# Nine instead of seven units of cached values on GpSimd, and later page requests on SyncE

### What does this kernel compute?

```python
v_past = cache_v[l][page_table].reshape(b_s, n_past, FOX_H, FOX_HD)
p = jax.nn.softmax(jnp.concatenate([s_past, s_new], axis=-1), axis=-1)
o = einsum('bhqk,bkhd->bqhd', p[..., :P], v_past) + einsum('bhqk,bkhd->bqhd', p[..., P:], v)
```

### Which lines change?

GpSimd works units 1, 2, 3, 5, 6, 7, 9, 10 and 13; TensorE keeps 0, 4, 8, 11, 12, 14 and 15. Where GpSimd has both halves of a sequence (units 2 and 3, 6 and 7), the second half adds all four of its products to the row that the first began: eight operations; the other seven units have seven. There are still seven rows. TensorE's units get a list of their own chunk numbers, and so do the requests, in place of the rules of three. v_add waits for six GpSimd units ahead of unit 8 and for all nine ahead of unit 15. What was set by V_AT[15] moves with it: from 200 to 202.

```diff
-V_AT = [155 + 3 * u for u in range(16)]
-V_SCALED = [1, 3, 5, 7, 9, 11, 13]
+V_SCALED = [1, 2, 3, 5, 6, 7, 9, 10, 13]
+V_AT = {0: 155, 4: 167, 8: 183, 11: 192, 12: 196, 14: 200, 15: 202}
+V_LOAD = [152, 155, 162, 164, 169, 173, 174, 179, 184, 188, 190, 194, 198, 199, 203, 205]
...
-                    if n == load_at(V_AT, u) + first // 2:
+                    if n == V_LOAD[u] + first // 2:
                         load_values(u, first)
...
-            b = u // 2
+            b, half = u // 2, u % 2
             pool.wait_ge(sem(f"kv{u % 2}"), 64 * (8 + u // 2 + 1))
...
-            if b == 4:
+            if u == 9:
                 pool.wait_ge(sem("v_added"), 1)
...
-                at = 32 * (8 * b + 4 + j) + b
+                at = 32 * (8 * b + 4 * half + j) + b
                 values = kv[:, u % 2, j, 0:MIX]
-                scaled = out if j == 0 else values
+                first = j == 0 and (half == 0 or u - 1 not in V_SCALED)
+                scaled = out if first else values
...
-                if j:
+                if not first:
                     then(pool.tensor_tensor(out, out, values, ALU.add))
...
-            pe.wait_ge(sem("v_scaled"), end)
+            pe.wait_ge(sem("v_scaled"), len([u for u in V_SCALED if u // 2 < end]))
...
-            if u in V_SCALED:
-                return
...
-                while units[1] < 16 and V_AT[units[1]] < done[0]:
-                    v_unit(units[1])
-                    units[1] += 1
+                for u, n in V_AT.items():
+                    if n + 1 == done[0]:
+                        v_unit(u)
```

More of the change, by code:

```diff
@@ L895, in v_fold @@
             ins.then_inc(sem("made"), 1)
-        units = [0, 0]
+        units = [0]
         def until(upto):
```

### What does the profiler show before the change?

The page is one execution under the profiler, slowest core; times in us unless marked ns, Lnnn a source line. Parts: engine busy times, 40 slices in busy tenths (PEclk is TensorE's granted clock), DMA queues, the critical chain, the costliest instruction groups (busy, mean ns, idle before and its releaser), DMA issues.

```text
span 1723.9 us, 33330 instructions
## 1 busy us (share of the span) xinstructions
PE 1699.3 (99%) x13788; PEld 1648.4 (96%) x13788; DVE 1077.7 (63%) x1263; ACT 798.8 (46%) x895; POOL 142.4 (8%) x148
## 2 busy tenths in 40 slices
PE   9999999999999999999999999999999999999995
PEld 8999888899999999999999999999999999999995
DVE  7888787756557666455587784444444444454655
ACT  5654544556544444444454554444444444333433
POOL 8200000000012555000000000000000000000000
PEclk9999999999999999999999999999999999999998
DMA  8565567776657877666555556555555555555651
GB/s 263 150 209 159 148 203 245 225 235 209 213 153 238 282 252 250 189 179 183 179 176 183 173 170 192 178 180 181 182 179 178 180 182 182 181 178 169 194 175 73
DMA packets 309126, 329.75 MB, mean 191 GB/s; under 512 B 12175, under 2 KB 289939, under 8 KB 308756
## 3 DMA queue, kind: packets, MB, share of 16 engines
q1 hardware_dynamic: 307612, 326.59, 61.7%
q10 hardware_dynamic: 1400, 1.54, 0.2%
HBM read 322.31 MB, written 5.77 MB: 190 GB/s over the span
## 4 chain that ended last, share of the span: by engine, by line
PE 96%; DVE 2%; DMA 1%; issue 0%; ACT 0%; ACTq 0%; SPq 0%; DVEq 0%
PE ps L778 15%; PE ps L779 15%; PE ps L1155 15%; PE ps L1156 15%; PE ps L780 15%; PE ps L1154 15%; PE ps L848 1%; PE ps L1027 1%; DMA w_in_ring<-in_w_in 1%; PE ps L827 0%; PE ps L883 0%; PE ps L816 0%; PE ps L801 0%; DVE w_split L1624 0%; PE ps L794 0%
## 5 line engine op out<-in xcount | busy, mean ns | idle before, releaser
L2310 DVE TENSOR_TENSOR w_lo<-w_raw,w_hi 128x1024 fp32r<-128x1024 f32 x264 | 322.8, 1225 | 326.0 <-ACT w_hi L1512 323.0
L1624 DVE TENSOR_TENSOR w_split<-w_in_ring,w_split 128x1024 fp32r<-128x1024 f32 x276 | 352.6, 1283 | 238.7 <-ACT w_split L1216 229.0
L778 PE MATMUL ps<-xh,w_split 128*128 128x264 f32 x1680 | 482.2, 287 | 1.7 <-DVE w_split L1624 1.7
L1512 ACT ACTIVATE w_hi<-w_raw 128x1024 fp32r<-128x1024 f32 x264 | 279.4, 1060 | 440.0 <-PE ps L1156 435.2
L779 PE MATMUL ps<-xl,w_split 128*128 128x264 f32 x1680 | 478.2, 285 | 0.0
L780 PE MATMUL ps<-xh,w_split 128*128 128x264 f32 x1680 | 476.7, 284 | 0.0
L1216 ACT ACTIVATE w_split<-w_in_ring 128x1024 fp32r<-128x1024 f32 x276 | 291.1, 1059 | 361.7 <-DMA w_in_ring<-in_w_in 268.1
L778 PEld LDWEIGHTS ps<-xh,w_split 128*128 128x128 f32 x1680 | 316.0, 188 | 20.2 <-issue 14.6
L1155 PE MATMUL ps<-x1l,w_hi 128*128 128x264 f32 x1152 | 327.8, 285 | 0.0
L1156 PE MATMUL ps<-x1h,w_lo 128*128 128x264 f32 x1152 | 327.0, 284 | 0.0
L1154 PE MATMUL ps<-x1h,w_hi 128*128 128x264 f32 x1152 | 326.0, 283 | 0.0
(11 more groups left out here) (473 smaller groups left out, 2138.8 us busy)
## 6 DMA issues: line engine op xcount, KB each, us to landing
w_in_ring<-in_w_in SPq DMA_DIRECT2D x210, 512.0 KB, 3.8
w_raw<-in_w_ffn_up SPq DMA_DIRECT2D x176, 512.0 KB, 3.5
w_raw<-in_w_ffn_down SPq DMA_DIRECT2D x88, 512.0 KB, 3.4
kv<-in_cache_k SPq DMA_DIRECT2D x64, 258.0 KB, 3.8
w_in_ring<-in_w_branch SPq DMA_DIRECT2D x32, 512.0 KB, 4.3
kv<-in_cache_v SPq DMA_DIRECT2D x64, 256.0 KB, 3.8
w_in_ring<-in_w_out SPq DMA_DIRECT2D x32, 512.0 KB, 3.4
x_t<-in_x SPq DMA_DIRECT2D x8, 264.0 KB, 6.6
```

What stands on the lines that cost most here:

```text
L778: nc.tensor.matmul(out, w_split[:, slot, 0, c], right_h[:, k, :], start=first, stop=False)
L1512: A_(w_hi[:, n % RING2, :], raw[:, n % RING2, :], ACT.Copy).then_inc(sem("hi2"), 1)
L1624: V.tensor_tensor(w_split[:, slot, 1, :], w_in_ring[:, slot, 1, :], w_split[:, slot, 0, :], ALU.subtract).then_inc(sem("lo_done"), 1)
L2310: V.tensor_tensor(w_lo[:, n % RING2, :], raw[:, n % RING2, :], w_hi[:, n % RING2, :], ALU.subtract).then_inc(sem("lo2"), 1)
```

### How long did it take before?

| | us |
|---|---|
| median of 3 runs (1726.18 to 1727.52) | 1726.88 |
| the profiled execution | 1725.65 |
| its span | 1723.9 |
| TensorE matmuls busy | 1699.3 (99%) |
| VectorE busy | 1077.7 (63%) |
| ScalarE busy | 798.8 (46%) |
| GpSimd busy | 142.4 (8%) |
| granted TensorE clock, mean | 0.995 |

### What was expected?

TensorE's stream plus its gaps was taken as the bound. -2.40 + 1.20 + 2.62 + 0.47 + 3.39 + 2.55 = +7.83, with 3.08 for the clock +10.91: 1736.6 us profiled, median 1737.8, range 1731 to 1745.

### Faster or slower?

Change in run time: +0.67%.

The changed kernel takes **1737.11 us** (median of 4 runs, 1736.06 to 1739.18), the kernel before 1726.53 in the same comparison (4 runs, 1724.29 to 1727.52). The ratio is 1.0067 with an interval of [1.0056, 1.0079]: slower by 0.7%. The profiled execution took 1736.64 us, its span is 1734.9, so 11.0 longer than before, and the mean granted clock is 0.994 for 0.995.

What follows compares the result with a forecast made beforehand.

Steps and rivals of the forecast that it cites:

- the page waits: TensorE waiting for pages ahead of four units: +2.62 (unit 11), +0.47 (unit 12), +3.39 (unit 14), +2.55 us (unit 15).
- the clock: Granted clock falling to 0.50 after two of the three waits at units 11, 14 and 15: +3.08 us.
- SyncE's pacing: SyncE's queue: the request for chunk n waits for chunk n-5; page requests stand behind the weight request of their index.
- the 6.31 of the sum: From a chunk's end to the data of the pair behind it: 0.03 + 1.18 + 5.1 = 6.31 us, 2.2 chunks.
- The 5.1 for landing: Second pair's start to GpSimd starting on the unit: 5.1 us, taken as the middle of 4.26 to 5.93.
- Unit 11: Its buffer is free only when GpSimd has done unit 9, counted at 11.87 us: TensorE waits 2.62 us.
- GpSimd works beside this run now and will after; no more is added for it.: VectorE's run of work ahead of chunk 167, from 571.36: the run doesn't move, so nothing added for GpSimd.
- its forecast 1.20: Chunk 167: TensorE gets there 1.20 us earlier but VectorE's run doesn't move, so it waits 1.20 longer.
- v_add ahead of unit 8: GpSimd's units 5 to 7 done at 43.7 us, needed at 44: no wait taken, no margin.
- Rival 3: GpSimd sets the pace, slowed beside VectorE to 14.2 us a unit: +9.7 over the forecast, 1747.5 us; chance 0.12.
- rival 4: Second pairs of units 14 and 15 land in 3.6 us, not 5.1: +1.7, 1728.6 us, not slower; chance 0.08.

Runs made afterwards that it cites:

- late-request run: Kernel before, seven units on GpSimd, with the requests of units 10 to 15 three chunk numbers later: 1745.29 us, ratio 1.0113.
- the splits won back: Changed kernel with only the first multiplication of GpSimd's units 2 and 3 left: 1734.76 us, ratio 1.005.
- the old places: Changed kernel, nine units on GpSimd, with TensorE's units and the requests at the old chunk numbers: 1733.77 us, ratio 1.0043.
- eight units: Eight units on GpSimd in a new order, with new places for TensorE's units and requests, against the kernel before: 1727.72 us, ratio 1.0008.
- the kernel with unit 3 early: Kernel before with unit 3's request four chunk numbers earlier: 1726.60 us, ratio 1.0007.
- the fastest kernel: Kernel before with unit 2's request one chunk earlier and unit 3's three chunks earlier: 1723.78 us, ratio 0.9989.

### Why was the prediction right, and where it wasn't?

1737.8 was forecast, 1737.11 came: slower, inside the range. The mechanism of its largest terms holds. That the sum comes out to within 1 us is luck: the page waits were 2.2 us and the clock 1.5 us smaller than forecast, and the splits, v_add, ml, the longer distances and the small products together 3.7 us larger.

*SyncE's pacing: right.* Units 11, 14 and 15 wait for their pages, and the request of the second pair hangs on the end of chunk V_LOAD[u] - 4. From the end of chunk 199's last matmul (696.61 + 0.28, 0.12 ahead of the request) to the data at 703.50 it took 6.61 for the 6.31 of the sum, so unit 14 came out at 3.68 for 3.39. For unit 15 it took 5.60 (709.27 to 714.87), so 0.7 less, and the wait is 1.69 for 2.55. The 5.1 for landing was a middle of scattered values, and the three units drew 5.30, 4.43 and 4.60. Unit 11 was oversized for one more reason: GpSimd's unit 9 took 11.5 and not 11.87. Unit 12 had no gap. Together the page waits are 6.8 for a forecast 9.03. The late-request run shows the mechanism without anything else of the change.

*The step that failed: "GpSimd works beside this run now and will after; no more is added for it."* That was true only of the run's first part. GpSimd stopped at 580.59 before, just ahead of the split for chunk 168; with unit 2 ahead of unit 3 it goes on to 588.39. The instructions of VectorE that begin beside it there take 0.6 to 1.1 longer each, and chunk 168, forecast with no wait, lost 1.15. The run in which GpSimd does little of units 2 and 3 shows that this is the cause. The 0.52 that chunk 167 lost above its forecast 1.20 is not: its run was as slow before. TensorE was 0.3 earlier since the start of the span, and the run began 0.33 and ended 0.24 later (581.91 for 581.67). The row to read was GpSimd's idle time behind unit 3, 10.60 ahead of 591.18: a free stretch on an engine off the critical path was sheltering another engine. The Trainium skill (SBUF — State Buffer, Who interferes with whom) has the rule: a VectorE instruction with two inputs in SBUF contends with a GpSimd instruction that reads there, and whichever of the two issues first holds the shared pair for its whole length. By that rule a split of VectorE's, which has two such inputs, must wait for the rest of the GpSimd operation that it finds running, and is not held up by one that begins after it. The trace agrees: the split at 587.18, in the row of 4.06, found an operation that ran to 588.39 and took 2.29, and one at 599.68, ahead of an operation that began at 600.37, took 1.23, as alone (the last section has the counts).

*v_add ahead of unit 8: just undersized.* "I take no wait; it has no margin": it was 0.40. Rival 3 is real, though, and comes out as soon as something else is repaired: 2.5 with the splits won back, 2.8 with the old places, 2.6 with eight units.

*The clock: oversized, and that made up for the step that failed.* Two falls were forecast, one came in the profiled execution, after the longest of the page waits; none after 2.87 at chunk 167. The four executions differ: two have a mean granted clock of 0.994 and two of 0.992, and as a fall of 3.4 us at 0.50 takes 0.001 off the mean, the latter had, by estimate, two falls more. The late-request run had four falls after four gaps, so one fall in three gaps was luck as well. The Trainium skill (TensorE: Matmul & The Clock Gate, HAM oscillation) tells of a kernel that fell back at every wait for a transfer; its waits are given as about 3 to 5 us. The prediction took this for all three; by that length a fall was due at unit 14 alone, whose wait was 3.68, and the trace after agrees; in the late-request run the clock also fell after waits of 2.60 and 2.84.

*What was not in the sum:* ml's wait, 0.8 longer. It is 0.5 to 0.7 in the four kernels here with seven units on GpSimd and 0.85 to 1.44 in the seven with eight or nine; why was not tried.

That the landings are fast (rival 4) fell with unit 14's 3.68.

### What carries over to other kernels?

Where the critical engine is 96% of the chain, taking 2.4 us from it is worth 2.4 us only if the engine that takes the work has that time free and if nobody was using its silence: look at what ran fast in its pauses. Where requests share one in-order queue with others and are keyed to the consumer's progress, lay the whole chain from the semaphore that lets the request go to the data (here 5.6 to 6.6 us, two chunks) against the consumer's due time, before calling a place "just free". Closing one gap ahead of a chain of waits shows the next one: of the four runs here that moved nothing but requests forward or uses back, the two that brought one request forward by itself won nothing, and what won was moving the use itself, or two neighbouring requests together and in the order of their need.

### What did the runs show that was not expected?

**A VectorE instruction is longer by what is left of the GpSimd operation that it finds running, less about 0.14 us, whatever its own size.** The cast of 4 x 256 at 581.94 found an operation that ran until 582.82 (580.91 + 1.91): 0.88 left, and it took 1.03 for 0.28. The operation on 4 x 1024 at 583.00 found one that ran until 584.19: 1.19 left, and it took 2.27 for 1.22. In the eleven profiles, 389 instructions that write w_split, bl, merged, cum, cum_q or cum_k between 540 and 720 began beside a running GpSimd operation; this holds within 0.02 us for 388 of them, and the other one began together with it. The 346 that began beside none took what they take alone, also where a GpSimd operation began before their end. So an instruction pays each time it begins beside GpSimd, and many small ones suffer more than a few large ones. Operations with one input in PSUM don't pay: the product that forms the gate took 0.69 at 665.00, wholly beside GpSimd, and 0.70 alone, while the sum with it, from two SBUF inputs, took 1.55 at 666.99 and 0.70 alone (kernel after).

**The length of a gap does not settle whether the clock falls.** The wait for w_lo, at the first weights of the SwiGLU, is nearly the same in every execution (2.01 to 2.28). Before, the clock fell after it (2.01 idle). In the kernel with unit 3 early (first row) and in the fastest kernel (second row) it did not; the windows right after show the clock as the third column from the right:

```profile
929.70:933.50 3.80, 3.80 (x32) 3.80 (x32) 3.62 (x5) 2.16 (x5) 0.00 (x0) 1.00 0.71 208
```

```profile
926.20:930.00 3.80, 3.80 (x33) 3.80 (x32) 3.62 (x5) 2.26 (x5) 0.00 (x0) 1.00 0.77 215
```

Both follow an idle time of 2.02. Over the eleven profiles 14 of 16 gaps of 2.4 us or more had a fall behind them, and 6 of 17 gaps between 1.69 and 2.28. At about 1.5 us each, falls that come and go with the same code go with much of the scatter of 1 to 3 us between executions of one kernel: of the runs of the kernel before beside the experiments, those with a mean clock of 0.996 have a median of 1724.1, those with 0.995 of 1725.7, those with 0.994 of 1727.0. A forecast can give a fall only a chance.
